# Weight units landed by halves of their columns in a hybrid pooling and short-convolution step

## The edit

Every whole unit but the first two is now moved by two DMAs, columns 0 to 1023 and 1024 to 2047, each with a semaphore of its own for its place. A transfer begins when the transfer that lies two units' columns in front of it has landed: among halves, the fifth in front. The wait for a free place stands before the first half alone. Users of a unit wait for both halves, or, where they already worked by halves or by blocks, for the half that they read.

```diff
-        def landed_in_front(w):
-            cols, u = 0, w - 1
-            while cols < 2 * UNIT_COLS:
-                cols, u = cols + UNITS[u][1], u - 1
-            return u
+        def in_halves(w):
+            return w not in FIRST_UNITS and UNITS[w][1] == UNIT_COLS
+
+        TRANSFERS = [t for w in range(NU) for t in (((w, 0), (w, 1)) if in_halves(w) else ((w, None),))]
+
+        def columns_of(w, h):
+            return (0, UNITS[w][1]) if h is None else (HALVES[h][0] * P, HALVES[h][1] * P)
+
+        def landed_in_front(n):
+            cols, t = 0, n - 1
+            while cols < 2 * UNIT_COLS and t >= 0:
+                a, b = columns_of(*TRANSFERS[t])
+                cols, t = cols + b - a, t - 1
+            return TRANSFERS[t] if t >= 0 else None
...
-            for w in range(len(FIRST_UNITS), NU):
-                source, cols = UNITS[w]
...
-                if BEFORE[w] is not None:
-                    sp.wait_ge(*place_free(BEFORE[w]))
-                u = landed_in_front(w)
-                if u in FIRST_UNITS:
-                    sp.wait_ge(first_landed[u], 16)
-                elif u > 0:
-                    sp.wait_ge(raw_landed[SLOT[u]], raw_count(u))
...
-                sp.dma_start(raw(w, 0, cols), source).then_inc(raw_landed[SLOT[w]], 16)
+            for n, (w, h) in enumerate(TRANSFERS):
+                if w in FIRST_UNITS:
+                    continue
+                if not h:
...
+                    if BEFORE[w] is not None:
+                        sp.wait_ge(*place_free(BEFORE[w]))
...
+                front = landed_in_front(n)
+                if front:
+                    sp.wait_ge(*landed(*front))
+                a, b = columns_of(w, h)
+                sp.dma_start(raw(w, a, b), UNITS[w][0][:, a:b]).then_inc(raw_landed[h or 0][SLOT[w]], 16)
...
# TensorE, products straight from the landed weights
-                    pe.wait_ge(raw_landed[SLOT[w]], raw_count(w))
                     for k in range(KD):
+                        if k in (0, KD // 2):
+                            pe.wait_ge(*landed(w, 0 if k == 0 else 1))
...
# ScalarE, hi by halves (the last 22 units), then hi in one instruction
                     for h, (k0, k1) in enumerate(HALVES):
-                        if h == 0:
-                            act.wait_ge(raw_landed[SLOT[w]], raw_count(w))
+                        act.wait_ge(*landed(w, h))
...
-                act.wait_ge(raw_landed[SLOT[w]], raw_count(w))
+                for h in range(2):
+                    act.wait_ge(*landed(w, h))
```

More of the change, by code:

```diff
@@ L259, in hybrid_stream_step @@
         first_landed = [sem(f"first_landed{w}") for w in FIRST_UNITS]
-        raw_landed = [sem(f"raw_landed{k}") for k in range(R_RAW + 7)]
+        raw_landed = [[sem(f"raw{h}_landed{k}") for k in range(R_RAW + 7)] for h in range(2)]
         ones_set = sem("ones_set")
@@ L346, in xg_ready, with landed @@
             return (xg_made, c + 1) if c < NXC - 1 else (xg_end_made, X_CHUNKS[-1][1])
-        def raw_count(n):
-            return 16 * SLOT[len(FIRST_UNITS):n + 1].count(SLOT[n])
+        def landed(w, h):
+            if w in FIRST_UNITS:
+                return first_landed[w], 16
+            here = [u for u in range(len(FIRST_UNITS), w + 1) if SLOT[u] == SLOT[w]]
+            return raw_landed[h or 0][SLOT[w]], 16 * (len(here) if not h else sum(map(in_halves, here)))
         def place(kind, i):
@@ L365, in _ @@
                 sp.dma_start(raw(w, 0, UNIT_COLS), UNITS[w][0]).then_inc(first_landed[w], 16)
-            for w in range(len(FIRST_UNITS), NU):
-                source, cols = UNITS[w]
-                if w == UNITS_OF[EARLY][0]:
-                    sp.dma_start(consts[:, KD:], consts_in[:, KD:]).then_inc(consts_landed, 16)
-                if BEFORE[w] is not None:
-                    sp.wait_ge(*place_free(BEFORE[w]))
-                u = landed_in_front(w)
-                if u in FIRST_UNITS:
-                    sp.wait_ge(first_landed[u], 16)
-                elif u > 0:
-                    sp.wait_ge(raw_landed[SLOT[u]], raw_count(u))
[L377 to L383, removed]
-                sp.dma_start(raw(w, 0, cols), source).then_inc(raw_landed[SLOT[w]], 16)
+            for n, (w, h) in enumerate(TRANSFERS):
+                if w in FIRST_UNITS:
+                    continue
+                if not h:
+                    if w == UNITS_OF[EARLY][0]:
+                        sp.dma_start(consts[:, KD:], consts_in[:, KD:]).then_inc(consts_landed, 16)
+                    if BEFORE[w] is not None:
+                        sp.wait_ge(*place_free(BEFORE[w]))
+                    if w == JOINS[IN_XG]:
+                        sp.wait_ge(h_made, NHC)
+                        sp.wait_ge(unit_done, UNITS_OF[EARLY][0])
+                    if w == JOINS[IN_X[0]]:
+                        sp.wait_ge(unit_done, units_done("GB", NJ - 1))
+                    if w == JOINS[IN_Y[0]]:
+                        sp.wait_ge(unit_done, units_done("AB", NJ - 1))
+                front = landed_in_front(n)
[3 more added lines that the diff above has]
+                sp.dma_start(raw(w, a, b), UNITS[w][0][:, a:b]).then_inc(raw_landed[h or 0][SLOT[w]], 16)
             sp.wait_ge(pool_tails_copied, NG)
@@ L495, in mix @@
                 wait_place("MIX", i)
-                pe.wait_ge(raw_landed[SLOT[w]], raw_count(w))
+                pe.wait_ge(*landed(w, None))
                 pe.wait_ge(diff_made, i + 1)
```

## The computation

```python
def layer(x, pool_buf, conv_buf, offset, norm_g, w_in, b_gate, w_pool_mix, pool_scale,
          w_conv, w_proj_pool, w_proj_conv, w_out):
    h = rmsnorm(x, norm_g)                                  # x: tokens x 2048
    proj = jnp.einsum('btd,dc->btc', h, w_in)               # w_in: 2048 x 10240
    xa, za, v, bg, cg, zb, ga, gb = jnp.split(proj, SPLIT_IDX, axis=-1)
    ya, new_pool = pool_mixer(xa, pool_buf, offset, w_pool_mix, pool_scale)
    ya = ya * jax.nn.silu(za)
    yc, new_conv = conv_mixer(cg * v, conv_buf, w_conv)
    yb = bg * yc * jax.nn.silu(zb)
    merged = (jax.nn.sigmoid(ga + b_gate[:D_MODEL]) * jnp.einsum('bte,ed->btd', ya, w_proj_pool)
              + jax.nn.sigmoid(gb + b_gate[D_MODEL:]) * jnp.einsum('bte,ed->btd', yb, w_proj_conv))
    x = x + jnp.einsum('btd,de->bte', merged, w_out)
    return x, new_pool, new_conv
```

## The kernel as it stood

| | |
|---|---|
| median of 3 runs | 393.45 us (393.24 to 403.63) |
| profiled execution, span of the slowest core | 380.4 us (cores 378.3 to 380.4) |
| TensorE matmul busy | 358.9 us, 94% |
| VectorE busy | 320.6 us, 84% |
| ScalarE busy | 282.0 us, 74% |
| DMA | 121.71 MB, mean 320 GB/s |
| granted TensorE clock, mean of the slowest core | 0.994 |

### One profiled run, no edit

One profiled execution on the slowest core, in us unless ns is written; L12 is line 12 of the kernel. 1 busy time (PEld: TensorE's weight loads), 2 busy tenths in 40 slices (PEclk: granted clock), 3 DMA queues, 4 the chain that ended last, 5 costly groups with the idle time before them and its releaser, 6 DMA issues.

```text
span 380.4 us, 8635 instructions; the slowest of 8 cores (378.3 to 380.4 us)
## 1 busy us (share of the span) xinstructions
PE 358.9 (94%) x3648; PEld 348.9 (92%) x3648; DVE 320.6 (84%) x322; ACT 282.0 (74%) x355; POOL 4.5 (1%) x9
## 2 busy tenths in 40 slices
PE   2999999999999989999899999999999999999992
PEld 2999998999899989998799999999999999899992
DVE  2548889897998799888998977988888887899995
ACT  3468669866887588659878777868686878788862
POOL 4000000000000000000000000000000000000000
PEclk9999999999999999999999999999999999999997
DMA  7999999999999999999999999999999999999933
GB/s 207 317 326 340 333 344 332 348 322 345 327 329 341 331 335 328 325 345 340 335 334 341 332 332 308 321 345 342 339 331 338 339 339 331 334 335 330 332 125 119
DMA packets 18183, 121.71 MB, mean 320 GB/s; under 512 B 2272, under 2 KB 2656, under 8 KB 3808
## 3 DMA queue, kind: packets, MB, share of 16 engines
q1 hardware_dynamic: 18144, 121.15, 95.1%
HBM read 119.89 MB, written 1.25 MB: 318 GB/s over the span
## 4 chain that ended last, share of the span: by engine, by line
DMA 84%; PE 10%; DVE 2%; ACT 1%; SPq 1%; issue 1%; DVEq 0%; ACTq 0%
DMA raw<-w_in_dram 56%; DMA xg<-w_in_dram 15%; DMA in_m<-w_in_dram 8%; PE ps L416 6%; DMA raw<-w_out_dram 5%; PE ps L421 3%; DVE lo L835 1%; ACT hi L645 1%; DVE xg L1116 1%; ACT hi L653 1%; SPq L365 0%; SPq L384 0%; SPq L361 0%; DVEq L158 0%; SPq L376 0%
## 5 line engine op out<-in xcount | busy, mean ns | idle before, releaser
L835 DVE TENSOR_TENSOR lo<-raw,hi 128x2048 bf16<-128x2048 f32 x74 | 169.1, 2289 | 30.4 <-ACT hi L653 25.2
L416 PE MATMUL ps<-x_op,hi 128*128 128x272 f32 (+2 forms) x1216 | 166.6, 293 | 5.2 <-ACT hi L653 4.9
L416 PEld LDWEIGHTS ps<-x_op,hi 128*128 128x128 f32 x1216 | 156.9, 188 | 7.8 <-ACT hi L653 5.4
L653 ACT ACTIVATE hi<-raw 128x2048 fp32r<-128x2048 f32 x63 | 120.5, 1913 | 40.5 <-DMA raw<-w_in_dram 36.3
L421 PE MATMUL ps<-x_bf,lo 128*128 128x136 bf16 (+2 forms) x1216 | 79.7, 224 | 0.0
L421 PEld LDWEIGHTS ps<-x_bf,lo 128*128 128x128 bf16 x1216 | 72.8, 98 | 2.5
L416 PE MATMUL ps<-m_op,hi 128*128 128x272 f32 x256 | 35.6, 292 | 0.4 <-ACT hi L645 0.3
L645 ACT ACTIVATE hi<-raw 128x1024 fp32r<-128x1024 f32 x30 | 30.1, 1050 | 7.7 <-DMA raw<-w_out_dram 4.7
L416 PEld LDWEIGHTS ps<-m_op,hi 128*128 128x128 f32 x256 | 32.8, 188 | 1.1 <-ACT hi L645 0.9
L835 DVE TENSOR_TENSOR lo<-xg,hi 128x2048 bf16<-128x2048 f32 x12 | 27.5, 2290 | 5.7 <-ACT hi L653 5.6
L835 DVE TENSOR_TENSOR lo<-in_m,hi 128x2048 bf16<-128x2048 f32 x12 | 27.5, 2288 | 3.7 <-ACT hi L653 3.7
(11 more groups left out here) (118 smaller groups left out, 257.3 us busy)
## 6 DMA issues: line engine op xcount, KB each, us to landing
raw<-w_in_dram SPq DMA_DIRECT2D x58, 1024.0 KB, 9.6
raw<-w_proj_dram SPq DMA_DIRECT2D x14, 1024.0 KB, 9.2
in_m<-w_in_dram SPq DMA_DIRECT2D x11, 1024.0 KB, 9.4
xg<-w_in_dram SPq DMA_DIRECT2D x11, 1024.0 KB, 9.1
raw<-w_out_dram SPq DMA_DIRECT2D x10, 1024.0 KB, 9.5
in_x<-w_out_dram SPq DMA_DIRECT2D x4, 1024.0 KB, 9.6
in_y<-w_out_dram SPq DMA_DIRECT2D x2, 1024.0 KB, 9.1
x<-x_t_dram SPq DMA_DIRECT2D x2, 608.0 KB, 6.0
```

What stands on the lines that cost most here:

```text
L416: return nc.tensor.matmul(out[:, 0:2 * w].rearrange("p (h n) -> p h n", h=2), hi[:, PART[n] % R_HI, k * P:(k + 1) * P], op, start=first, s ...
L653: nc.scalar.activation(hi[:, n % R_HI, 0:cols], raw(w, 0, cols), ACT.Copy).then_inc(hi_made, 1)
L835: nc.vector.tensor_tensor(lo[:, n % R_LO, 0:cols], raw(w, 0, cols), f32(hi[:, n % R_HI, 0:cols]), ALU.subtract).then_inc(lo_made, 1)
```

## On the chip

The edit cost 3.3% of the run time.

The changed kernel took 406.48 us (404.56 to 408.61) against 393.35 us before: a ratio of 1.033, with a 95% interval of 1.030 to 1.036. It is slower, outside the range.

The account below looks back on a forecast made before the run. It took DMA and TensorE as almost level from 20 to 340 us, then TensorE alone. Gains of 0 to 1 us from the DMA-bound stretch, 0 to 1 us from less queueing and nothing in the tail gave 392.6 us, range 387.5 to 397.5.

Parts of the forecast that it names:

- The rate stays within one per cent: DMA-bound stretch, 20 to 340 us: 4 KB rows replacing 8 KB rows keep 331 to 336 GB/s within one per cent.
- The strongest way to slower: 4 KB rows or shallower queue cost 3% of rate, 9.6 us; tail hides 4, giving 399 us; over 2% slower: 0.06.
- the tail: From about 334 us to 372 us: unbroken matmuls, data about 4 us ahead of TensorE; nothing to gain there.
- Some 7.8 us of work queued is enough: Transfer queue: 2.5 MB queued instead of 3 MB, some 7.8 us of work, far more than an issue on SyncE costs.
- 0 to 2 us are to be won: 0 to 1 us ending the DMA-bound stretch, 0 to 1 us from less queueing before the places, nothing in the tail.
- TensorE and the feed were nearly level: Between 20 and 340 us: DMA share 1.00, while TensorE idles only 7.8 us, 2.0% of 393.45, the most a perfect feed gives.

## Looking back

### Why the prediction was wrong

Kernels were timed on three chips, and on the second and the third each time beside the kernel before.

**The main cause: where the half rows lie in DRAM.** The kernel is fed at the limit of its reads: before the change core 4 read 334 to 336 GB/s with a DMA share of 0.99 to 1.00. A half unit is 128 rows of 4 KB at a pitch of 8 KB (from the start of one row to the start of the next), so one transfer touches only every second block of 4 KB. Core 4, at the full clock, then read 306 to 326 GB/s, a mean of 314.5, at a DMA share of 0.98 to 1.00, and went from 379.5 to 401.3 us. With the very same transfers from weights stored half by half, in one piece, the kernel took 387.83 us where the kernel before took 382.63 us (1.015). With the pitch of the rows moved from 8 KB to 12 KB and the transfers left as they were, the slower of the two cores that were at a clock of 0.97 to 0.99 throughout took 386.6 us (median of five executions; a sixth, with these cores at 0.90, is left out), against 401.9 us with the change and 379.6 us before (1.018 and 1.059). That the pitch of 8 KB is the cause, and not a gap as such, is shown; that uneven use of DRAM blocks is the mechanism is inferred from it.

The Trainium skill, page "DMA: Bandwidth & Descriptors", section "Latency and other measured facts", reports that copies slow down at large power-of-two row pitches and that padding the pitch by 4 KB restored the rate; its explanation, that the rows' streams fall on the same memory channels, it calls an inference. Its pitches are 512 KB to 8 MB. Here a pitch of 8 KB with half of each row read cost 6% of the rate, and padding by 4 KB took the ratio from 1.059 to 1.018: the remedy agrees, at a far smaller pitch.

**"The rate stays within one per cent": the step that failed.** The prediction saw the bytes unchanged and 4 KB rows in place of 8 KB rows, and put the rate at within one per cent of before; no row of its trace shows a transfer with gaps, and the gaps are not among its terms. On core 4 the rate fell by 6.1%. Over the 320 us from 20 to 340 us that alone is 335 / 314.5 - 1 = 6.5%, or 20.9 us; the core grew by 21.8 us. On core 5 it fell from 335 to 319 GB/s, which by the same sum is 16 us; the core grew by 15.9 us.

**The strongest way to slower had the right form and the wrong size.** It held that rows of 4 KB or the shallower queue might cost 3% of the rate, 9.6 us, less 4 us that the tail hides. Rows of 4 KB by themselves cost 1.5% of the time: whole units, three queued, moved in rows of 4 KB took 388.19 us against 382.63 us. The shallower queue costs nothing where the halves lie in one piece: five of them in front took 387.83 us. With the gaps kept and six halves in front instead of five, 3 MB queued, the kernel still took 402.38 us, 1.053 times the kernel before. Whether the depth is worth a hundredth beside the gaps stays open: by the median core at a clock over 0.97 six in front took 1.048 times the kernel before and five, on another chip, 1.059 times. The tail hid about 1 us, not 4: the transfers of core 4 faded out some 23 us later (in windows of 2 us) and the core ended 21.8 us later. On the slowest core the chain of work that ended last followed transfers until 379 us of 405.1, where before the change it was TensorE alone from 334 us on.

**"Some 7.8 us of work queued is enough": right for halves in one piece.** The DMA share stayed at 0.98 to 1.00 with the change, and halves in one piece, five in front, cost no more than whole units in rows of 4 KB.

**"0 to 2 us are to be won": not seen.** Where the halves were cheapest, in one piece, they were level with whole units in the same rows (387.83 and 388.19 us). Two readings of the prediction are loose, and nothing hangs on them: the row gives 9.6 us from issue to landing where it says 9.5, and its sum of 0 to 2 us does not single out 392.6.

**TensorE and the feed were nearly level, and the clock probably hid part of the loss.** On the first chip the measured ratio is 1.033, while cores at a clock of 0.97 to 0.99 on the third lost 5.9%. The profiled execution before had a span of 380.4 us at 0.994, but the timed median is 393.35 us, and on the second chip, at 0.97 to 0.99 in six of seven executions, the kernel before took 382.63 us; after the change the time and the span of the profiled execution are 406.9 and 405.1 us. So the prediction added terms read at the full clock to a time that was probably not taken at it. After the change six cores were granted 0.81 to 0.82 from 20 to 180 us. This is one of them, core 7:

```profile
100.00:180.00 80.00, 80.00 (x740) 79.23 (x739) 67.34 (x74) 55.88 (x70) 0.00 (x0) 0.81 1.00 334
...
260.00:340.00 80.00, 80.00 (x867) 79.13 (x866) 71.40 (x63) 62.69 (x79) 0.00 (x0) 1.00 0.98 321
```

TensorE is busy 80.00 of 80 us in both, so it is TensorE that sets the pace there, and the core takes 393.3 us, as long as the timed kernel before. The likely reading is that the timed executions before had this clock too and were bound by TensorE, so only the part of the slower feed that goes beyond that showed. The other three timed executions of the change on this chip had mean clocks of 0.89 to 0.92 on all eight cores, which fits; no clock of the timed executions before is on record, so this stays argued. What is shown is the extreme of it: with a die held at 0.82 to 0.84 the kernels before and after the change took the same, 415.75 and 416.19 us.

**What stays open:** which property of a pitch of 8 KB slows the reads was not taken apart, and the 1.5% that rows of 4 KB cost was not split further. Some of it may be a pause: in whole units with such rows, SyncE waited 6.4 us for TensorE to free a place, where it waited 1.2 us before, with the clock at 0.86 between 20 and 30 us; there is no trace of the kernel before on that chip.

### What to carry to other kernels

When a transfer is cut in two for an earlier start, look at what each part reads: a unit that was one piece in DRAM becomes rows with gaps, and in a kernel that lives at the limit of its reads those gaps can cost more than the start can bring. Cut along the layout, or store the parts one behind the other. When TensorE and the feed are level, compare cores at the same granted clock: a throttled TensorE hides a slower feed.

### What the runs showed of the hardware

- 128 rows of 4 KB at a pitch of 8 KB were read at 306 to 326 GB/s per core with all eight cores reading (core 4 on the first chip); at a pitch of 12 KB at a mean of 327 GB/s (second die of the third chip); in one piece at 320 to 332 GB/s (slowest core on the second chip); whole rows of 8 KB at 334 to 336 GB/s (core 4 on the first chip). A full DMA share does not tell these apart: it was 0.96 to 1.00 in all four.
- The cores part under the gaps: with six halves in front and clocks of 0.987 to 0.991 their spans were 390.5 to 400.0 us in one execution, where with halves in one piece they lay within 2.0 us of each other.
- Transfers to 64 partitions, in one piece of 512 KB, ran at only 227 to 249 GB/s with a DMA share of 1.02, and took the kernel to 529.37 us.
- A die held at a granted clock of 0.82 to 0.84 for a whole execution put this kernel at about 416 us, with 8 KB rows (415.75 us), with the change (416.19 us) and at the pitch of 12 KB (416.16 us).
- One die can hold two clocks at once: in the profiled execution of the change cores 4 and 5 had a mean clock of 0.997 and 0.996, cores 6 and 7 of the same die 0.924 and 0.922.
